# Moving the l2 sums, the state products and the triangular solve in a hand-written order of a hybrid decoder layer, and reordering the loads of the block inverse

## The chip, the cores and the metric

The kernel runs as one program on one core of a Trainium2 chip. The metric is the time of one execution on the device in microseconds (us); lower is better. The core has five engines that run side by side, each with its own queue of instructions in order: PE (TensorE, matmuls), ACT (ScalarE), DVE (VectorE), POOL (GpSimd) and SP (SyncE, which here only issues DMA transfers). They wait for each other through semaphores. An engine whose next instruction waits does nothing else meanwhile.

## The reference

One decoder layer for 512 prompt tokens and 8 sample tokens that share the weights, width 1024, float32 throughout:

```python
h = rmsnorm(x); proj = h @ w_in
o_a = a_u * causal_128x128_mix(rmsnorm(gelu(a_v)))          # branch A
q, k, v = split(silu(causal_conv4(qkv_pre)))                # branch B: gated DeltaNet, 8 heads of 128
q = l2norm(q) * 128**-0.5;  k = l2norm(k)
m = where(strict, (k*beta) @ k.T * decay, 0)
sol = triangular_solve(m + I, [v*beta, k*beta*exp(G)])      # unit lower triangular
o_b = rmsnorm(q*exp(G) @ S + (q @ k.T * decay) @ u) * silu(z);  S = S*gl + kd.T @ u
o_c = cross_attention(q_m, 256 memory tokens)               # branch C
x = x + (g_a*o_a + g_b*o_b + g_c*o_c) @ w_o
x = x + hier_moe(rmsnorm(x))                                # 4 groups of 8 experts, top 1 and top 2
y = rmsnorm(x)
```

Two lines matter here. The l2 norm needs the sum of squares of every token and head of q and k. And the solve: the kernel forms the inverse of the unit lower triangular matrix of a chunk (128 tokens here) explicitly, first of its 32x32 diagonal blocks, then merged to 64 and 128.

## The kernel before, in words

**The list of events.** `make_schedule` writes one list, `SCHEDULE`, of what happens in which order. Each engine's program walks the same list and issues its own part of each event, so the list sets the order on all five queues. Its backbone are the projection tiles: tile j is 128 columns of a weight block j//2 against all 520 tokens, 8 x 3 x 2 = 48 matmuls (each product is split in a high and a low part, hence 3, and the tokens in two halves, hence 2). Tiles 0 to 55 are the other projections, 56 to 79 the 24 q, k and v tiles (`QKV_TILE` = 56), 80 to 95 the gates gb and z (`GB_TILE` = 80), 96 on the output projection. The q/k/v tiles are issued in two parts and those from 80 in four, with small events between the parts: `put(j, ...)` places events after the second part's start, i.e. at the end of tile j, `gap(g, ...)` after quarter g of the tiles from 80 on, and the line with `("l2", t)` after the first half of a tile. `after` maps (tile, part) to the events that follow it.

**What stands around a tile.** For an even tile SP has loaded a weight block; ACT copies the high part of the next block (w_h, L1325), DVE subtracts for the low part (w_l, L1808). Behind a q/k/v tile t, ACT copies PSUM twice (xpad L1378, cacc L1381, which frees the PSUM unit), DVE adds three convolution taps (L1874), and ACT takes the Silu of tile t - 1 (L1387), with a table load before it where another function was used in between. POOL squares that Silu into l2sq (L1712). PE sums the squares over the channels with four small products, event l2(t) (L1183), and DVE copies the sums to ln_n (L2028). The slowest part of the l2 event on PE is that l2sq is its stationary operand, one load for each of the four products.

**PSUM.** Tiles use units 0 and 1 of four; the small events share units 2 and 3. The dictionaries after the schedule count for each event how many earlier users of its unit must have been released (`FREE_FROM`, `side_free`) and how many products must be done (`MM_FROM`, `side_mm`). `begin(ev)` waits for the unit, `mmed(engine, ev)` for PE's product of an event, `freed(engine, ev)` for its release. `l2` and `l2_s` are on unit 3, `rows` and `sd_bcast` on unit 2; `sd_state`, `sd_cols`, `kk`, `kq` and others take 2 and 3 in turn.

**The steps between tiles 69 and 97.** kk(n) forms the decayed k k^T for half the heads of a chunk (PE, then ACT's exponentials into `stage`, L1405, then DVE's product, L2054), SP stores it and a32(c) loads its diagonal 32x32 blocks. l2_s (L1197) is the l2 sum of the sample tokens, ln(1) and rows(1) make the decay rows of q (rows_b, L2047). sd_prep, sd_bcast (L1202), sd_state (L1214), sd_cols (L1222) and sd_u compute the sample tokens' step against their recurrent states; s_ring holds 4 of 8 heads' states at a time, and ACT copies each sd_state product to sd_raw (L1585), of which there is one buffer. `solve(a, b)` (L2064, L2067) are steps a to b - 1 of 31 on DVE, two instructions each, that invert all 32x32 blocks at once; after step 30 DVE writes the transposed copy inv_t (L2074). inv_store writes both to memory, t_load(c) loads the blocks of chunk c into two zeroed tiles, t_lo from `inv_rows[0]` and t_up from `inv_rows[1]` (L629), and mt4(c) (L932) is the first merge product; it needs both tiles (`t_loaded` at 128 per chunk) and m_t, loaded behind them.

## Time and profile before

| | us |
|---|---|
| median of three runs | 1442.82 |
| lowest and highest | 1439.95, 1443.5 |
| the profiled execution | 1442.82 |
| its span (first to last instruction) | 1440.6 |

Busy time in the profiled execution: PE 1295.3 us (90% of the span), its weight loads 1014.5, DVE 497.9, ACT 448.9, POOL 132.7. The mean granted clock of PE was 0.954 of full speed. The costliest group of instructions are the projection tiles' matmuls (L837): 3840 entries, 793 us. The experts run from about 891 us to the end, and for most of that time the 16 DMA engines move weights at about 430 GB/s.

How to read it: the rows below the change give times from the start of the span. "Busy" is the time in which an engine executed; the text in brackets at a row's end is how long the engine was idle before it and whose result ended that idle time. PEld are PE's weight loads, which overlap the matmuls. The page's slices of 36 us show PE nearly full up to 830 us with one weak place between 540 and 620 us, where its share of busy time and its clock both fall.

### The profile page before, as it was taken

The numbers are of one execution on the slowest core, as the hardware profiler recorded it, in microseconds if no ns is written. First come the engines' busy times: TensorE is split into PE (matmuls) and PEld (weight loads), VectorE is DVE, ScalarE is ACT, GpSimd is POOL, SyncE is SP. The second block draws the span as 40 slices with busy tenths as digits, with TensorE's granted clock in tenths as the row PEclk, the third lists the DMA queues.
The fourth block names the chain that finished last, engine by engine and source line by source line (L and its number), as shares of the span: only waits on it lengthen the run. The fifth ranks groups of instructions, "written<-read, shape, count | busy, mean of one in ns | idle before, by whom it ended". The sixth has DMA issues, their size and how long they took to land. (4 is left out here: it accounts for less than half of the span.)

```text
span 1440.6 us, 23838 instructions
## 1 busy us (share of the span) xinstructions
PE 1295.3 (90%) x10297; PEld 1014.5 (70%) x10297; DVE 497.9 (35%) x894; ACT 448.9 (31%) x769; POOL 132.7 (9%) x194
## 2 busy tenths in 40 slices
PE   3999998999999999899998964999999999999945
PEld 3999987888999987799997954445544454444534
DVE  6332333433356556724347566101010010100123
ACT  5432215432244565625554732110110101101011
POOL 2310000000222110101110110000000000000000
PEclk9999999999999999999998977999999999999965
DMA  5222229441442233331221834699999999999842
GB/s 204 89 88 90 88 88 342 162 176 54 168 133 89 78 96 136 77 98 55 75 85 55 322 144 176 265 427 427 431 432 429 432 430 430 430 427 431 361 112 75
DMA packets 65933, 313.61 MB, mean 218 GB/s; under 512 B 29730, under 2 KB 38306, under 8 KB 44099
## 3 DMA queue, kind: packets, MB, share of 16 engines
q1 hardware_dynamic: 63555, 308.27, 54.8%
q0 software_dynamic: 2304, 4.26, 0.8%
q8 instruction: 57, 0.93, 0.3%
q14 instruction: 17, 0.14, 0.0%
HBM read 295.80 MB, written 20.84 MB: 220 GB/s over the span
## 5 line engine op out<-in xcount | busy, mean ns | idle before, releaser
L837 PE MATMUL pp<-ht_h,w_h 128*128 128x260 f32 x1280 | 271.4, 294 | 9.1 <-DVE ht_l L1924 9.1
L837 PE MATMUL pp<-ht_h,w_l 128*128 128x260 f32 x1280 | 261.2, 286 | 0.0
L837 PE MATMUL pp<-ht_l,w_h 128*128 128x260 f32 x1280 | 260.9, 286 | 0.0
L837 PEld LDWEIGHTS pp<-ht_h,w_h 128*128 128x128 f32 x1280 | 201.3, 193 | 14.8 <-issue 14.2
L837 PEld LDWEIGHTS pp<-ht_l,w_h 128*128 128x128 f32 x1280 | 200.8, 192 | 0.0
L837 PEld LDWEIGHTS pp<-ht_h,w_l 128*128 128x128 f32 x1280 | 200.7, 192 | 0.0
L1808 DVE TENSOR_TENSOR w_l<-raw,w_h 128x2048 fp32r<-128x2048 f32 x52 | 121.2, 2330 | 101.6 <-ACT w_h L1325 101.4
L1012 PE MATMUL pp<-e_down,act_t 128*64 128x512 f32 x512 | 113.4, 596 | 18.5 <-ACT act_t L1653 18.5
L1002 PE MATMUL pp<-sel,h2p 104*128 104x128 bf16 x2040 | 119.1, 222 | 10.9 <-DVE sel L2309 10.9
L1002 PEld LDWEIGHTS pp<-sel,h2p 104*128 104x128 bf16 x2040 | 116.5, 99 | 11.0 <-DVE sel L2309 11.0
L1325 ACT ACTIVATE w_h<-raw 128x2048 fp32r<-128x2048 f32 x52 | 99.5, 1914 | 61.4 <-PE pp L837 57.8
L1012 PE MATMUL pp<-e_up,xt 128*64 128x512 f32 x512 | 113.1, 595 | 4.9 <-DMA e_up<-in_w_up 4.6
L1012 PE MATMUL pp<-e_gate,xt 128*64 128x512 f32 x512 | 112.6, 593 | 1.1 <-ACT xt L1641 1.1
L1012 PEld LDWEIGHTS pp<-e_down,act_t 128*64 128x64 f32 x512 | 35.3, 137 | 86.3 <-issue 64.0
L1012 PEld LDWEIGHTS pp<-e_up,xt 128*64 128x64 f32 x512 | 35.8, 137 | 81.3 <-issue 66.8
L2343 DVE TENSOR_SCALAR y_sb<-pp,slot_w 128x512 f32<-128x512 f32 x16 | 12.0, 751 | 223.7 <-PE pp L1012 223.7
L1641 ACT ACTIVATE xt<-pp 128x1024 f32<-128x1024 f32 x17 | 17.4, 1023 | 228.7 <-PE pp L1002 228.7
L1012 PEld LDWEIGHTS pp<-e_gate,xt 128*64 128x64 f32 x512 | 36.8, 137 | 73.6 <-issue 73.6
L1874 DVE SCALAR_TENSOR_TENSOR cacc<-xpad,params,cacc 128x512 f32<-128x512 f32 x72 | 62.2, 863 | 57.5 <-ACT cacc L1381 55.8
L2338 DVE TENSOR_TENSOR act_r<-pp,sg 128x512 f32<-128x512 f32 x16 | 11.1, 691 | 203.4 <-PE pp L1012 203.4
L1771 POOL TENSOR_TENSOR fill<-fill 128x1 f32<-128x1 f32 x48 | 16.8, 356 | 458.3 <-DVE y_sb L2343 299.0
L1650 ACT ACTIVATE sg<-pp 128x512 f32<-128x512 f32 x16 | 9.6, 597 | 141.1 <-PE pp L1012 141.1
(416 smaller groups left out, 1656.4 us busy)
## 6 DMA issues: line engine op xcount, KB each, us to landing
e_gate<-in_w_gate SPq DMA_DIRECT2D x16, 4096.0 KB, 19.8
e_down<-in_w_down SPq DMA_DIRECT2D x32, 2048.0 KB, 13.5
e_up<-in_w_up SPq DMA_DIRECT2D x16, 4096.0 KB, 22.6
raw<-in_w_blk SPq DMA_DIRECT2D x52, 1024.0 KB, 5.2
kv_ring<-in_cache_k SPq DMA_DIRECT2D x8, 1024.0 KB, 7.1
kv_ring<-in_cache_v SPq DMA_DIRECT2D x8, 1024.0 KB, 5.0
s_ring<-in_state_gdn SPq DMA_DIRECT2D x16, 512.0 KB, 5.7
yt<-y_rows SPq DMA_DIRECT2D x5, 832.0 KB
```

Source lines behind the costliest of these rows:

```text
L837: last = mm(dst, w_[:, k, cs], x_[:, k, ts], start=(k == 0 and q == 0), stop=(k == KD - 1 and q == 2))
L1002: last = mm(pp[0][:, k // 4, (k % 4) * 128:(k % 4 + 1) * 128], src[:, t, k * 128:(k + 1) * 128], sel[:, t, :, :], start=(i == 0), stop=(i ...
L1012: last = mm(out[rows], lhs[:, rows], w, start=start, stop=stop, skip_group_check=True)
L1325: fn(w_h[b % 2][:], raw[b % 3][:], ACT.Copy).then_inc(hi_ready, 1)
L1641: fn(xt[:].rearrange("p (a k) n -> p a (k n)", a=2), pp[0][:], ACT.Copy).then_inc(xt_ready, 1)
L1650: fn(sg[:], pp[1][:, 0, :], ACT.Silu).then_inc(silu_done, 1)
L1771: return tt(fill[:, 4 + i:5 + i], fill[:, 3:4], fill[:, 3:4], ALU.mult)
L1808: tt(w_l[b % 3][:], raw[b % 3][:], w_h[b % 2][:].bitcast(F32), ALU.subtract).then_inc(lo_ready, 1)
L1874: ins = stt(c_[:, 0:SEQ], x_[:, tap:tap + SEQ], param("w_conv", 4 * SLOT[t] + tap), c_[:, 0:SEQ], ALU.mult, ALU.add)
L2338: tt(act_r[:], pp[1][:, 1, :], sg[:], ALU.mult).then_inc(act_ready, 1)
L2343: ts_(y_sb[j][:, 512:], pp[2][:, 1, :], slot_w[j][:, 0:1], None, ALU.mult)\
```

## The change

Three things are edited. In the schedule, l2(t) is placed after the first half of tile 58 + t instead of 59 + t. Still in the schedule, the products sd_state(0) and (1) move from tiles 77 and 78 to 76 and 77, each now ahead of what stood before it; the 31 solve steps start at tile 78 instead of 77 and end in gap 4 instead of gap 3; conv_s(1) moves from gap 0 to gap 1 and sd_u from gap 1 to gap 4, behind the last solve step. Third, t_load: POOL clears t_lo first and then t_up, in the place where it cleared t_lo, without the earlier wait that was t_up's own; SP waits once for both and issues the eight loads of t_lo and t_up in turn.

```diff
     for t in range(2 * NH):
-        after.setdefault((QKV_TILE + t + 3, 0), []).append(("l2", t))
+        after.setdefault((QKV_TILE + t + 2, 0), []).append(("l2", t))
...
-    put(76, ("rows", 1))
-    put(77, ("sd_bcast",), ("sd_state", 0), ("solve", 0, 6))
-    put(78, ("sd_cols", 0), ("sd_state", 1), ("solve", 6, 11))
-    put(79, ("sd_cols", 1), ("solve", 11, 15))
-
-    gap(0, ("conv_s", 1), ("solve", 15, 18))
-    gap(1, ("sd_u",), ("solve", 18, 22))
...
+    put(76, ("rows", 1), ("sd_state", 0))
+    put(77, ("sd_bcast",), ("sd_state", 1))
+    put(78, ("sd_cols", 0), ("solve", 0, 5))
+    put(79, ("sd_cols", 1), ("solve", 5, 10))
+
+    gap(0, ("solve", 10, 13))
+    gap(1, ("conv_s", 1), ("solve", 13, 16))
...
+    gap(4, ("zero",), ("turn_v", 0), ("solve", 24, 31), ("sd_u",))
...
             def load_inverse(c):
 
-                sp.wait_ge(t_zero, 2 * c + 1)
-                for i, dst in ((1, t_up[c % 2]), (0, t_lo)):
-                    if i == 0:
-                        sp.wait_ge(t_zero, 2 * c + 2)
-                    for b in range(4):
-                        blk = slice(32 * b, 32 * b + 32)
-                        own = slice(32 * b + NH * c, 32 * b + NH * c + NH)
-                        sp.dma_start(dst[blk, :, blk], inv_rows[i, own].rearrange("h i k -> i h k")).then_inc(t_loaded, 16)
+                sp.wait_ge(t_zero, 2 * (c + 1))
+                for b in range(4):
+                    blk = slice(32 * b, 32 * b + 32)
+                    own = slice(32 * b + NH * c, 32 * b + NH * c + NH)
+                    sp.dma_start(t_lo[blk, :, blk], inv_rows[0, own].rearrange("h i k -> i h k")).then_inc(t_loaded, 16)
+                    sp.dma_start(t_up[c % 2][blk, :, blk], inv_rows[1, own].rearrange("h i k -> i h k"))\
+                        .then_inc(t_loaded, 16)
...
                 elif e == "t_load" and ev[1]:
                     n = ev[1]
-                    if n >= 2:
-                        mmed(pool, ("tr", n - 2))
-                    nc.gpsimd.memset(t_up[n % 2][:], 0.0).then_inc(t_zero, 1)
                     mmed(pool, ("tx5", n - 1))
                     nc.gpsimd.memset(t_lo[:], 0.0).then_inc(t_zero, 1)
+                    nc.gpsimd.memset(t_up[n % 2][:], 0.0).then_inc(t_zero, 1)
```

PE's queue in the middle of tile 58, before (w_h and w_l are the weight block's parts, ht_h and ht_l the tokens'):

```order
L837 MATMUL pp<-ht_l,w_h_183 128x260 x2
L837 MATMUL pp<-ht_h,w_l_181 128x260 x2
L837 MATMUL pp<-ht_h,w_h_183 128x260 x2
L837 MATMUL pp<-ht_l,w_h_183 128x260 x2
L837 MATMUL pp<-ht_h,w_l_181 128x260 x2
L837 MATMUL pp<-ht_h,w_h_183 128x260 x2
L837 MATMUL pp<-ht_l,w_h_183 128x260 x2
```

and with the change:

```order
L836 MATMUL pp<-ht_l,w_h_183 128x260 x2
L836 MATMUL pp<-ht_h,w_l_181 128x260 x2
L1182 MATMUL pp<-consts,l2sq_163 128x1 [waits l2_sq,side_free3]
L1182 MATMUL pp<-consts,l2sq_163 128x1 x3
L836 MATMUL pp<-ht_h,w_h_183 128x260 x2
L836 MATMUL pp<-ht_l,w_h_183 128x260 x2
L836 MATMUL pp<-ht_h,w_l_181 128x260 x2
```

The first l2 sum, l2(0), now stands in the middle of this tile, where there was none. Each of the other 15 has moved from the tile behind in the same way, and tile 74 has none left.

ACT's queue from tile 76's Silu to tile 79's first copy, before (sd_raw is the copy of an sd_state product, w_h the high part of block 40):

```order
L1387 ACTIVATE qkv<-cacc_160 128x512 [waits conv_sum]
L1378 ACTIVATE xpad_158<-pp 128x520 [waits conv_sum,ext_ready,conv_zero,tile_mm]
L1381 ACTIVATE cacc_160<-pp,params 128x520 [waits conv_silu]
L1387 ACTIVATE qkv<-cacc_159 128x512 [waits conv_sum]
L1585 ACTIVATE sd_raw<-pp 128x1024 [waits side_mm]
L1325 ACTIVATE w_h_182<-raw_177 128x2048 [waits tile_mm,raw_loaded1]
L1378 ACTIVATE xpad_157<-pp 128x520 [waits conv_sum,ext_ready,conv_zero,tile_mm]
L1381 ACTIVATE cacc_159<-pp,params 128x520 [waits conv_silu]
L1387 ACTIVATE qkv<-cacc_160 128x512 [waits conv_sum]
L1585 ACTIVATE sd_raw<-pp 128x1024 [waits side_mm]
L1378 ACTIVATE xpad_158<-pp 128x520 [waits conv_sum,ext_ready,conv_zero,tile_mm]
```

and with the change:

```order
L1386 ACTIVATE qkv<-cacc_160 128x512 [waits conv_sum]
L1584 ACTIVATE sd_raw<-pp 128x1024 [waits side_mm]
L1377 ACTIVATE xpad_158<-pp 128x520 [waits conv_sum,ext_ready,conv_zero,tile_mm]
L1380 ACTIVATE cacc_160<-pp,params 128x520 [waits conv_silu]
L1386 ACTIVATE qkv<-cacc_159 128x512 [waits conv_sum]
L1584 ACTIVATE sd_raw<-pp 128x1024 [waits side_mm]
L1324 ACTIVATE w_h_182<-raw_177 128x2048 [waits tile_mm,raw_loaded1]
L1377 ACTIVATE xpad_157<-pp 128x520 [waits conv_sum,ext_ready,conv_zero,tile_mm]
L1380 ACTIVATE cacc_159<-pp,params 128x520 [waits conv_silu]
L1386 ACTIVATE qkv<-cacc_160 128x512 [waits conv_sum]
L1377 ACTIVATE xpad_158<-pp 128x520 [waits conv_sum,ext_ready,conv_zero,tile_mm]
```

Both sd_raw copies are one tile further forward. The second stands before w_h of block 40 and before tile 78's copies, and it still needs sd_cols(0), which PE has behind tile 78.

DVE's queue from sd_bcast's copies on, before (inv_s and inv are the solve steps, w_l the low part of block 40, cacc tile 78's convolution, s_sv sd_cols(0)'s copies):

```order
L2093 COPY s_bc<-pp 128x128 [waits side_mm]
L2094 COPY s_qk<-pp 128x64
L2064 TENSOR_TENSOR inv_s<-a_115,inv 128x31 [waits zeroed,a32_loaded]
L2067 TENSOR_TENSOR inv<-inv,inv_s 128x31 [waits dve_chain]
L2064 TENSOR_TENSOR inv_s<-a_115,inv 128x60 [waits dve_chain]
L2067 TENSOR_TENSOR inv<-inv,inv_s 128x30x2 [waits dve_chain]
L2064 TENSOR_TENSOR inv_s<-a_115,inv 128x87 [waits dve_chain]
L2067 TENSOR_TENSOR inv<-inv,inv_s 128x29x3 [waits dve_chain]
```

and with the change:

```order
L2090 COPY s_bc<-pp 128x128 [waits side_mm]
L2091 COPY s_qk<-pp 128x64
L1805 TENSOR_TENSOR w_l_180<-raw_177,w_h_182 128x2048 [waits w_hi_ready]
L1871 SCALAR_TENSOR_TENSOR cacc_159<-xpad_157,params,cacc_159 128x512 [waits psum_free0]
L1871 SCALAR_TENSOR_TENSOR cacc_159<-xpad_157,params,cacc_159 128x512 [waits dve_chain] x2
L2098 COPY s_sv<-pp 128x8 [waits side_mm]
L2098 COPY s_sv<-pp 128x8 x7
L2061 TENSOR_TENSOR inv_s<-a_115,inv 128x31 [waits zeroed,a32_loaded]
```

The six solve steps that stood before w_l are gone from here; the first of the solve now stands behind tile 78's convolution and the s_sv copies.

## Rows read from the trace of the kernel before

**Rows 1.** view of stretches: us, busy us by engine, PE clock, DMA share, GB/s

```profile
401.00:519.00 118.00, 117.09 (x988) 116.08 (x987) 69.79 (x91) 57.37 (x84) 26.09 (x52) 1.00 0.29 93
519.00:625.00 106.00, 90.60 (x677) 83.65 (x675) 63.28 (x153) 54.91 (x107) 9.39 (x18) 0.90 0.35 108
```

**Rows 2.** PE's waits, 405 to 770 us: us in total, times, longest

```profile
PE pp L932 <- issue: 3.5, 1, 3.5
...
PE pp L1183 <- DVE small L2056: 1.4, 3, 0.5
```

**Rows 3.** timeline, ordinary tile: start, us, engine, line, instruction, idle before

```profile
425.90 0.61 ACT L1378 ACTIVATE xpad<-pp 128x520 f32<-128x520 f32 x1 [3.15 <-PE pp L837]
...
427.68 1.09 POOL L1712 TENSOR_TENSOR l2sq<-qkv 128x512 f32<-128x512 f32 x1 [0.80 <-ACT qkv L1387]
...
428.59 0.95 PE L1183 MATMUL pp<-consts,l2sq 128*128 128x1 f32 x8
```

**Rows 4.** timeline, tile with a table load, ACT and POOL

```profile
472.52 0.60 ACT L1378 ACTIVATE xpad<-pp 128x520 f32<-128x520 f32 x1 [1.64 <-PE pp L837]
...
475.73 1.24 POOL L1712 TENSOR_TENSOR l2sq<-qkv 128x512 f32<-128x512 f32 x1 [2.23 <-ACT qkv L1387]
```

**Rows 5.** timeline, PE, an l2 sum that waits

```profile
491.99 1.05 PE L1183 MATMUL pp<-consts,l2sq 128*128 128x1 f32 x8 [0.44 <-DVE small L2056]
```

**Rows 6.** timeline, PE, waits and the clock after; last a stretch

```profile
244.61 0.39 PE L818 MATMUL pp<-w_h,mem_h 128*128 128x256 f32 x1 [1.36 <-DVE mv L1851]
...
250.80 5.41 PE L1155 MATMUL pp<-mk,qc 128*128 128x256 f32 x16 [2.05 <-ACT dec_end L1470]
...
700.73 1.14 PE L969 MATMUL pp<-t_up,t_lo 64*64 64x64 f32 x16 [1.36 <-DVE small L2056]
...
702.70:705.80 3.10, 3.10 (x17) 3.10 (x16) 0.00 (x0) 1.14 (x7) 1.82 (x2) 0.50 0.00 0
```

**Rows 7.** timeline, tiles 75 to 77: PE, ACT, DVE

```profile
532.26 0.80 PE L1197 MATMUL pp<-s_sq,consts 128*128 128x128 f32 x2 [2.58 <-DVE ln_n L2028]
...
540.00 0.60 ACT L1378 ACTIVATE xpad<-pp 128x520 f32<-128x520 f32 x1 [4.29 <-PE pp L837]
...
544.44 2.17 ACT L1405 ACTIVATE stage<-pp,col_g 128x128 f32<-128x128 f32 x8
...
552.89 0.28 DVE L2047 CAST rows_b<-pp 96x128 bf16<-96x128 f32 x1
...
558.34 2.69 PE L1214 MATMUL pp<-s_ring,s_kq 128*32 128x512 f32 x16 [3.19 <-DVE s_qk L2094]
...
561.08 1.02 ACT L1585 ACTIVATE sd_raw<-pp 128x1024 f32<-128x1024 f32 x1 [4.97 <-PE pp L1214]
562.00 1.91 ACT L1325 ACTIVATE w_h<-raw 128x2048 fp32r<-128x2048 f32 x1
```

**Rows 8.** timeline, DVE from tile 78 to inv_t; first PE

```profile
567.63 1.04 PE L1222 MATMUL pp<-consts,sd_raw 128*128 128x128 f32 x8
...
564.01 2.29 DVE L1808 TENSOR_TENSOR w_l<-raw,w_h 128x2048 fp32r<-128x2048 f32 x1 [2.29 <-ACT w_h L1325]
...
569.05 2.33 DVE L1874 SCALAR_TENSOR_TENSOR cacc<-xpad,params,cacc 128x512 f32<-128x512 f32 x3 [2.75 <-ACT cacc L1381]
...
578.78 2.33 DVE L1874 SCALAR_TENSOR_TENSOR cacc<-xpad,params,cacc 128x512 f32<-128x512 f32 x3 [2.88 <-ACT cacc L1381]
...
591.14 0.27 DVE L2109 TENSOR_TENSOR s_u<-s_sv,s_bc 128x64 f32<-128x64 f32 x1
...
602.25 1.13 DVE L2074 COPY inv_t<-inv 128x1024 f32<-128x1024 f32 x1
```

**Rows 9.** timeline, the loads for c = 1: POOL, SP, PE

```profile
635.08 0.96 POOL L1743 MEMSET t_lo<- 128x1024 f32 x1 [42.57 <-PE pp L969]
...
636.06 1.78 SPq L629 DMA_DIRECT2D t_lo<-inv_rows  x4
...
641.12 1.89 PE L932 MATMUL pp<-t_lo,m_t 128*128 128x64 f32 x16
```

More of the change, by code:

```diff
@@ L163, in make_schedule @@
     put(74, ("ln", 1), ("l2_s",), ("sd_prep",))
-    put(76, ("rows", 1))
-    put(77, ("sd_bcast",), ("sd_state", 0), ("solve", 0, 6))
-    put(78, ("sd_cols", 0), ("sd_state", 1), ("solve", 6, 11))
-    put(79, ("sd_cols", 1), ("solve", 11, 15))
-    gap(0, ("conv_s", 1), ("solve", 15, 18))
-    gap(1, ("sd_u",), ("solve", 18, 22))
-    gap(2, ("solve", 22, 26))
-    gap(3, ("solve", 26, 31))
-    gap(4, ("zero",), ("turn_v", 0))
+    put(76, ("rows", 1), ("sd_state", 0))
[4 more added lines that the diff above has]
+    gap(1, ("conv_s", 1), ("solve", 13, 16))
+    gap(2, ("solve", 16, 20))
+    gap(3, ("solve", 20, 24))
+    gap(4, ("zero",), ("turn_v", 0), ("solve", 24, 31), ("sd_u",))
     gap(5, ("turn_v", 1), ("inv_store",))
@@ L1733, in _ @@
                     mmed(pool, ("l2", 2 * NH - 1))
+                    nc.gpsimd.memset(t_lo[:], 0.0).then_inc(t_zero, 1)
                     nc.gpsimd.memset(t_up[0][:], 0.0).then_inc(t_zero, 1)
-                    nc.gpsimd.memset(t_lo[:], 0.0).then_inc(t_zero, 1)
                     nc.gpsimd.memset(x_mid[:], 0.0).then_inc(zeroed, 1)
```

## The prediction, made before the changed kernel was run

> **What bounds the kernel now.** I first split the span with the view of stretches [rows 1]. From 401 to 519 us, where the q/k/v tiles run, PE is busy 117.1 of 118 us and its granted clock is 1.00. From 519 to 625 us it is busy 90.6 of 106 us with a mean clock of 0.90. So in this half of the kernel the time is PE's queue plus what PE waits for, and a microsecond of wait put into the first stretch has no idle time in front of it to vanish in. The list of PE's waits, read next, names the longest, 3.5 us at mt4(0) [rows 2]; the timeline gives two more of the weak stretch, 2.58 and 3.19 us [rows 7]. Everything after the mixers (router, experts) starts from PE's last tiles, so I take a shift of PE's queue at 770 us as a shift of the end.
>
> Times below are from the profiled execution. It took 1442.82 us (span 1440.6), which is also the median of the three runs, so differences are added to 1442.8. Differences under 0.3% (4.3 us) count as no change. "Tile 57" is PE's tile by the schedule's own number.
>
> **Part 1: the 16 l2 sums move one tile forward.** l2(t) reads l2sq(t), which POOL makes from the Silu of tile 56+t, and ACT computes that Silu behind its copies of tile 57+t. Before, PE comes to l2(t) in the middle of tile 59+t; now in the middle of tile 58+t, the tile that is running while ACT and POOL do this work. The two clocks to compare both start at ACT's xpad copy, call it X.
> - Ordinary tile [rows 3]: X = 425.90, l2sq ends at 427.68+1.09 = 428.77 = X+2.87. PE stands at the middle of the next tile at 428.59 = X+2.69 (the l2 there is now two sums old). Where a sum does wait, PE starts about 0.05 us after the release and its series takes 1.05 instead of 0.95 us [rows 3, 5]. So the wait costs 2.87+0.05-2.69+0.10 = 0.33 us. Ten sums are of this kind (t = 1 to 9 and 11): 3.3 us.
> - Tile with a table load before the Silu [rows 4]: X = 472.52, l2sq ends at 475.73+1.24 = 476.97 = X+4.45. The cost is 4.45+0.05-2.69+0.10 = 1.91 us. POOL's multiply has this late form four times (t = 0, 10, 13, 15): 7.6 us.
> - t = 12 and 14 come behind the decay blocks of four heads each, which occupy PE ahead of the tile, so their squares are ready; the small wait of 0.5 us on bank 3 that stands there before [rows 2, 5] stays.
> On DVE the copy of each sum (ln_n) also comes a tile earlier, behind that tile's w_l. Queued behind it is the tile's convolution, which needs the end of the tile, half a tile later, so nothing is late by it.
> Part 1 costs 10.9 us. Bounds: the ordinary kind 0 to 0.5 each, the late kind 1.7 to 2.0.
>
> The Trainium skill (ScalarE: Activation LUTs, "What ACT_TABLE_LOAD costs") puts a switch of table at 1.28 us for the load plus 1.38 us for a drain, an estimate of 2.66 us by that page. The rows of this case show less: POOL idles 2.23 us before its late multiply against 0.80 us before the ordinary one [rows 3, 4], 1.43 us more. By the page's sum each of the four late sums would cost 1.2 us more, 4.9 us in all; the rows decide.
>
> **The clock behind these waits.** After a wait of 2.05 us PE ran 16 matmuls in 5.41 us, and after one of 1.36 us there was a stretch of 3.1 us at a granted clock of 0.50, the 1.2 GHz level, from which it rose to 2.4 GHz again [rows 6]. 3.1 us at half speed costs 1.55 us. The waits of 0.44 us show no fall. The four late sums idle PE for about 1.7 us each, inside the range that did lower it; I take all four, 6.2 us. Bounds: 0 and 6.2.
>
> **Part 2: the state and solve steps.** I follow the queues from tile 74 with tile 73 held at its old time.
> - l2_s waited for DVE's ln_n copy, which stood behind the w_l of the same tile: 2.58 us [rows 7], plus a slow stretch of some 1.3 us, plus the third 0.5 us wait of an l2 [rows 2], while 0.9 us of l2 work [rows 3] has left tile 74. Tile 75 starts at about 528.8 instead of 532.7.
> - What follows is paced by ACT, not by PE: ACT idled 4.29 us for tile 75 [rows 7], finds it ready now, copies it that much earlier and reaches the kk exponentials 4.2 us earlier, 540.2 for 544.44. DVE's rows_b copy ends at 548.9 for 553.17.
> - sd_state(0) now stands directly behind rows(1) on the same bank pair, so PE waits for that rows_b copy: from about 543.3 (tile 76 done) to 549.0, 5.6 us. It replaces the 3.2 us wait behind sd_bcast [rows 7]. Queued behind it on PE is tile 77. Before, sd_state(0) and the tile behind it took 9.3 us together with their slow start (558.34 to 567.63 [rows 7, 8]); that gives 558.3, and sd_bcast (0.9), sd_state(1) (2.8) and tile 78 (5.8, 48 matmuls at the full clock as in rows 3's stretch) bring PE to 567.8 at the end of tile 78, against 567.63 before. PE's gain is used up here.
> - sd_state(1) is now copied by ACT before tile 78, and that copy waits for PE's sd_cols(0), which stands behind tile 78. So ACT is held through the whole of tile 78, with w_h of block 40 behind it in its queue, and DVE behind that with w_l. ACT resumes at 568.8, copies 1.02 us, splits 1.91 us [rows 7]; DVE resumes at 571.8. Before, DVE had that w_l and the first six solve steps (from 558.3 to 561.7, where its idle time before w_l begins: 3.5 us) done in this tile [rows 7, 8].
> - From there DVE has work without a gap. Before it took 39.4 us from w_l (564.01) to the end of inv_t (603.38), of which 2.75 and 2.88 us idle [rows 8]: 33.7 us of work. Add the 3.5 us of solve steps and take off the 1.8 us of sd_u (seven small instructions, the first in rows 8), which now follows inv_t: 35.4. inv_t ends at 607.3 instead of 603.38, 3.9 us later.
> - The waiting for the inverse ends the stage: inv_t, its store, the loads, then mt4(0), for which PE waited 3.5 us [rows 2]. PE is itself held longer before it (conv_s(1) on DVE is 4.2 us later, then turn_v(2); then s_norm behind kq on DVE), but comes to mt4(0) still about 1 us ahead of the data. mt4(0), and all behind it, is 3.9 us later.
> Bounds: 0 if ACT and DVE catch up, 7 if the late DVE also delays s_norm by the whole 7 us that its queue is behind there.
> Moving the a32 loads behind the state loads on SP costs nothing, as the solve that needs them now starts two tiles later. The state loads stand as far ahead of sd_state(1) as before, so no wait is added.
>
> **Part 3: the order of the zeroing and of the inverse loads.** For c = 0 all loads wait for inv_stored anyway. For c = 1 the t_up half (memset and 4 loads) was done ahead; now POOL clears t_lo (635.08 to 636.04) and t_up (0.9 more), and SP issues 8 loads instead of 4 (1.78 us per 4) [rows 9]. The last lands 1.8 us after its issue, at about 642.1, and mt4(1) stood at 641.12: 0.9 us. For c = 2 and 3 there is more room: 0. Bounds 0 to 2.7.
>
> **Sum.** 10.9+6.2+3.9+0.9 = 21.9 us; 1442.8+21.9 = 1464.7 us.
>
> **Rivals.**
> 1. The waits are as worked out but do not lower the clock. For it: a wait of 1.36 us at 243 us was followed by matmuls at full rate [rows 6]. Against it: the same length lowered it at 701 us. 1442.8+15.7 = 1458.5 us.
> 2. The lag is taken back in the weak stretch: ACT and DVE run ahead there while PE is late, so that the 3.5 us wait at mt4(0) [rows 2] and the new 5.6 us wait are taken up by what part 1 adds. Against it: ACT's xpad copy waits for PE tile after tile, so ACT and DVE are late with it. If those 9.1 us and the 3.9 of part 2 go, it is 1451.7 us; if the clock's falls go as well, 1445.5.
> 3. Faster. The place is l2_s at 532.26: the wait that goes there and its slow stretch (4.4 us), with the 3.2 us behind sd_bcast and 0.8 us of slow clock, are worth 8.4 us, 1434 us. It decides if POOL's squares stand ready at X+2.6 in every tile and rows_b is copied before tile 76 ends. The rows put the squares at X+2.87 and X+4.45.
> 4. Worse: POOL meets DVE on the squares, or ten small idle times keep PE's clock low over more of the 118 us. A tenth of that stretch at half speed is 10 us: 1475 us. The Trainium skill (SBUF — State Buffer, "SBUF: two separate sides") speaks for the first form: a GpSimd instruction and a VectorE one with two SBUF inputs share a port pair as a lock. Here the l2 squares end before DVE's w_l starts, so no price follows.
>
> **How the numbers follow.** Forecast 0.57 (its own range 1460 to 1469), rival 1 0.22, rival 2 0.09, rival 3 0.04, rival 4 0.08. Slower: forecast, rivals 1 and 4 and about half of rival 2, 0.91. No change: the other half, 0.05. Faster: 0.04. The range reaches down to 1453 (no fall of the clock, ordinary sums free, part 2 at 1) and up to 1471 (part 2 at 7, part 3 at 2).
>
> **What would show it.** PE's waits should list the l2 line with some 14 entries on POOL l2sq, 4 of them near 1.7 to 1.9 us, with the granted clock of 401 to 535 us under 1.00. The row of l2_s should have no wait, sd_state one of about 5.6 us on DVE rows_b, sd_raw on ACT a wait through tile 78, and inv_t should end some 21 us later than 603.38. It is wrong if the l2 line has no waits on POOL, or if mt4(0) comes less than 10 us later than at 614.81.

## The result and the profile after

| | before | changed |
|---|---|---|
| median, us | 1441.38 | 1462.38 |
| lowest and highest, us | 1439.86 to 1443.50 | 1461.36 to 1466.94 |
| profiled execution, us | 1442.82 | 1462.07 |
| its span, us | 1440.6 | 1459.9 |
| PE busy in it, us | 1295.3 | 1297.9 |

The ratio is 1.0155, with a 95% interval of 1.0137 to 1.0174: 22.3 us slower (19.7 to 25.1) on 1441.4. The two medians, of four executions each, differ by 21.0 us; the ratio takes in all 13 executions of the changed kernel on record, whose mean is 1463.8 us. The forecast was 1464.7 us. PE does the same work, 2.6 us more of busy time. The loss is waiting, which is why the first thing to read is the list of PE's waits, here of the changed kernel from 401 to 790 us (us in total, times, longest). Source lines stand 1 to 3 lower than before.

```profile
PE pp L891 <- ACT qkv L1523: 9.3, 1, 9.3
PE pp L1182 <- POOL l2sq L1711: 8.4, 13, 1.7
PE pp L1213 <- DVE rows_b L2044: 5.7, 1, 5.7
PE pp L1236 <- DVE small L2053: 3.4, 1, 3.4
PE pp L931 <- DMA t_up<-inv_rows: 2.2, 1, 2.2
PE pp L968 <- DVE small L2053: 1.4, 1, 1.4
...
PE pp L931 <- issue: 1.0, 1, 1.0
PE pp L1213 <- DMA s_ring<-in_state_gdn: 1.0, 1, 1.0
```

Two rows answer to [rows 2]: the wait at mt4(0) (L931, "issue") fell from 3.5 to 1.0 us, and the 0.5 us wait of the l2 line on a bank is listed once (0.4 us) instead of three times. In their place stand 8.4 us on POOL's squares, 5.7 us at sd_state(0), and 2.2 us at mt4(1). The 2.58 us wait of l2_s [rows 7] is gone.

Next, the stretches of [rows 1], changed kernel:

```profile
401.00:519.00 118.00, 110.83 (x885) 107.35 (x883) 63.13 (x83) 51.78 (x78) 22.55 (x48) 0.97 0.22 75
519.00:625.00 106.00, 85.27 (x664) 77.20 (x662) 65.29 (x152) 56.62 (x108) 13.16 (x20) 0.92 0.34 102
```

PE idles 7.2 us in the first stretch, where it idled 0.9.

To see where the time went I set marks into both timelines and counted from one point, ACT's first copy of the q/k/v stretch (tile 56's xpad). The changed kernel reached that point 2.95 us earlier (398.09 for 401.04), though nothing ahead of it was changed. Two rows of the stretches view show it, of before and then of the changed kernel, 200 to 300 us: the clock fell there in one execution and not in the other.

```profile
200.00:300.00 100.00, 94.37 (x722) 79.28 (x722) 39.07 (x56) 39.05 (x57) 0.46 (x1) 0.97 0.54 201
```

```profile
200.00:300.00 100.00, 93.95 (x753) 78.96 (x757) 39.11 (x57) 39.78 (x59) 0.47 (x1) 1.00 0.54 201
```

| mark | before | changed | later by, from tile 56 |
|---|---|---|---|
| tile 56's xpad | 401.04 | 398.09 | 0 |
| tile 73's xpad | 519.55 | 532.08 | 15.5 (0.9 of it is the l2 sum that now stands ahead of it) |
| inv_t begins | 602.25 | 619.80 | 20.5 |
| mt4(0) | 614.81 | 631.53 | 19.7 |
| mt4(1) | 641.12 | 658.90 | 20.7 |
| mt4(3) | 715.46 | 734.91 | 22.4 |
| span | 1440.6 | 1459.9 | 22.3 |

So part 1 cost 15.5 - 0.9 = 14.6 us, part 2 19.7 - 14.6 = 5.1 us, part 3 22.4 - 19.7 = 2.7 us, and behind mt4(3) nothing more was lost or won. These are differences of two single executions at marks. What stands at a mark holds the clock as well, and the clock of the kernel before was low behind its own mt4(0), which matters for part 3 (see the run without the third part below).

**Part 1 in the rows.** An ordinary sum (POOL's square, then PE), and a late one, changed kernel:

```profile
433.69 0.60 ACT L1377 ACTIVATE xpad<-pp 128x520 f32<-128x520 f32 x1 [5.34 <-PE pp L836]
...
435.48 1.08 POOL L1711 TENSOR_TENSOR l2sq<-qkv 128x512 f32<-128x512 f32 x1 [0.81 <-ACT qkv L1386]
...
436.71 1.02 PE L1182 MATMUL pp<-consts,l2sq 128*128 128x1 f32 x8 [0.16 <-POOL l2sq L1711]
...
480.64 1.02 PE L1182 MATMUL pp<-consts,l2sq 128*128 128x1 f32 x8 [1.73 <-POOL l2sq L1711]
```

POOL's squares are no later against xpad than in [rows 3] and [rows 4]; PE now comes to them too soon. Between two xpad copies lie 7.06 us where it was 6.66, so an ordinary sum costs 0.40 us. A tile with a late sum takes 8.63 us, 1.97 more than 6.66. Ten and four of these make 11.9 us, and one fall of the clock goes with the other 2.8: a granted clock of 0.51 over 7.00 us is 3.4 us of lost clock, and the 0.5 us wait of the next tile's sum is not there any more. That fall follows the third of the four late waits; the stretches behind the first, the second and the fourth show none (the clock is the third column from the end):

```profile
408.00:412.00 4.00, 3.55 (x30) 3.58 (x31) 2.37 (x2) 0.79 (x1) 0.30 (x1) 1.00 0.01 2
480.00:484.00 4.00, 3.36 (x28) 3.39 (x29) 2.37 (x2) 0.98 (x1) 0.49 (x1) 1.00 0.05 16
507.00:514.00 7.00, 7.00 (x35) 6.62 (x35) 0.17 (x1) 0.71 (x2) 0.04 (x1) 0.51 0.00 0
528.00:532.00 4.00, 3.96 (x33) 3.94 (x34) 0.17 (x1) 0.00 (x0) 0.00 (x0) 1.00 0.00 0
```

**Part 2 in the rows.** ACT's queue held by the second sd_raw copy, and DVE's held behind it:

```profile
561.31 3.64 PE L1213 MATMUL pp<-s_ring,s_kq 128*32 128x512 f32 x16 [5.69 <-DVE rows_b L2044]
...
582.55 1.03 ACT L1584 ACTIVATE sd_raw<-pp 128x1024 f32<-128x1024 f32 x1 [9.83 <-PE pp L1221]
...
585.41 2.29 DVE L1805 TENSOR_TENSOR w_l<-raw,w_h 128x2048 fp32r<-128x2048 f32 x1 [10.51 <-ACT w_h L1324]
...
619.80 1.08 DVE L2071 COPY inv_t<-inv 128x1024 f32<-128x1024 f32 x1
```

ACT copies the product of sd_state(1) only when PE has done sd_cols(0) behind tile 78; it stands idle for 9.83 us before that copy. From DVE's w_l at 585.41 to the end of inv_t at 620.88 it is 35.5 us without a gap.

**Part 3 in the rows.** Five of SP's eight issues for c = 1 (the second column is how long the issue itself took, not the transfer), and then PE at mt4(1).

```profile
652.40 0.33 SPq L626 DMA_DIRECT2D t_lo<-inv_rows  x1
652.77 0.45 SPq L627 DMA_DIRECT2D t_up<-inv_rows  x1
...
654.25 1.75 SPq L626 DMA_DIRECT2D t_lo<-inv_rows  x1
656.05 0.45 SPq L627 DMA_DIRECT2D t_up<-inv_rows  x1
...
657.04 0.45 SPq L627 DMA_DIRECT2D t_up<-inv_rows  x1
...
658.90 2.15 PE L931 MATMUL pp<-t_lo,m_t 128*128 128x64 f32 x16 [2.17 <-DMA t_up<-inv_rows]
```

One issue of the eight took 1.75 us where the others took 0.45. Of the 2.17 us of wait only 1.1 show at mt4(1) as lateness against the kernel before, and a fall of the clock from 660.5 to 664.5 brought 1.7 more until mt4(2).

### The profile page after: what moved, and what is told of

Its sections match the earlier page's. It is cut to its first block and busy times, and to the rows that moved or that the text cites. A ratio compares the mean times of both kernels' runs of the same rounds, so it can differ in the third digit from the quotient of the medians.

```text
span 1459.9 us, 23837 instructions
## 1 busy us (share of the span) xinstructions
PE 1297.9 (89%) x10297; PEld 1013.6 (69%) x10297; DVE 497.8 (34%) x894; ACT 448.7 (31%) x769; POOL 134.4 (9%) x194
```

## The experiments

Ratios are to the kernel before, timed beside each on the same chip (medians 1438.4 to 1439.9 us). Microseconds made of a ratio are that ratio times this median.

For every execution, profiled or not, the mean granted clock is on record. (1 - mean clock) times the span is called the lost clock below. For the kernel before it is 61.1 to 62.6 us in the mean of each of the four groups of 11 to 22 executions timed beside the experiments, for the changed kernel 71.1 us in the mean of 13. Among executions of one kernel, 1 us more of it goes with about 0.5 us more of time, so it is a sign of what the clock did and not a sum of microseconds to be added.

### The three parts one by one

The edits are those of the change, one part at a time on the kernel before.

> The kernel before with only the 16 l2 sums moved one tile forward; steps and loads as before. Theory: at the end of tile 73 the move has cost 10 x 0.40 + 4 x 1.97 = 11.9 us, and 0 to 6 us of slow clock, some 3 in the mean. With l2(15) out of tile 74, its ln_n copy no longer stands behind that tile's w_l, so l2_s loses its 2.58 us wait and the slow stretch behind it, and the solve (and mt4(0)) comes 4.3 us earlier for it. Net 14.6 - 4.3 = 10.3 us: about 1451.7 us. Rival 1 (the gain at l2_s is taken by another wait before mt4(0)): 14 to 15 us, about 1456. Rival 2 (the weak stretch takes the lag back, mt4(0) stays within 5 us of its old place): under 1446.

Measured: 1455.23 us, ratio 1.0115 (1.0099 to 1.0131), 16.6 us. The mechanism is there in the profile: tile 73 comes 15.0 us late, l2_s waits no longer, mt4(0) is 11.6 us late and mt4(3) 10.4, near the theory's 10.3. But the profiled execution was the fastest of four (1451.71; the others 1453.58 to 1457.71). By the time the theory missed: the interval, 14.3 to 18.9 us, leaves out its 10.3 and takes in rival 1's 14 to 15, though rival 1's reason is not in the profile. What the other three lost besides was not profiled; their mean clock is 0.949 to 0.954 against 0.955 in the profiled one. The lost clock is 69.0 us in the mean of the four and 65 in the profiled one, which points at more falls of the clock without showing where.

> The kernel before with only the state and solve steps moved. Theory: without the earlier l2(15), rows_b is copied at 553.2 as before, sd_state(0) starts there instead of at tile 76's end (548.4), tile 77 ends near 562.7, sd_state(1) (3.8 us with its wait for the states) and tile 78 near 573.3, ACT's second sd_raw copy starts near 574.3, w_l of block 40 near 577.2 and inv_t ends 35.5 us later at 612.7 instead of 603.4: plus 9 us, about 1450.6 us. So the part is dearer alone than in the changed kernel, where the l2_s gain pays 4 of it. Rival 1 (PE's order matters, not the held ACT queue): the 5.1 us that the two profiles showed between tile 73 and mt4(0), 1446.5. Rival 2 (nothing, all of the loss is in the l2 sums): 1441 to 1443.

Measured: 1444.41 us, ratio 1.0031 (1.0019 to 1.0042), 4.5 us. The waits are as the theory said, in the profile of this kernel:

```profile
PE pp L892 <- ACT qkv L1524: 9.2, 1, 9.2
PE pp L1214 <- DVE rows_b L2047: 4.7, 1, 4.7
PE pp L1237 <- DVE small L2056: 3.5, 1, 3.5
PE pp L1197 <- DVE ln_n L2028: 2.6, 1, 2.6
```

inv_t begins 8.0 us later than before, mt4(0) is 7.2 us late, mt4(3) 6.0. Behind l2_s the clock did not fall this time, which explains 1.4 us of the missing ones. The sign and the place hold; the price of 9 us was too high, and by the interval 6.0 is its upper end.

> The kernel before with only the new order of the zeroing and of the inverse loads. Theory: mt4(1) waits 2.2 us for the last t_up load where it did not wait, of which 1.1 us is lost, and the clock falls behind the wait for 1.7 us more: plus 1 to 2.7 us, 1442.4 to 1444.1. Rival (the wait seen is only there because PE and SP stand otherwise in the changed kernel, and here the loads land in time): no wait at mt4(1), 1441.4.

Measured: 1447.58 us, ratio 1.0044 (1.0030 to 1.0058), 6.3 us: more than either expected. In the profile the wait is 2.46 us and the fall behind it is long. First PE's row, then the stretch behind it:

```profile
642.56 1.69 PE L931 MATMUL pp<-t_lo,m_t 128*128 128x64 f32 x10 [2.46 <-DMA t_up<-inv_rows]
...
643.00:650.50 7.50, 7.50 (x39) 7.50 (x39) 1.37 (x3) 0.00 (x0) 0.00 (x0) 0.54 0.00 0
```

From mt4(0) to mt4(2) the kernel needs 5.8 us more than before, 2.5 up to mt4(1) and 3.3 behind it. The nine executions lie at 1441.6 to 1449.3 us, five of them within 0.9 us of 1447.6. So in this profile the wait is 2.5 us and the slow clock behind it 3.3. The lost clock is 66.3 us in the mean of the nine, 4.5 more than before, which fits: the clock's answer is the larger part.

### Inside part 3

```diff
 (kernel before, load_inverse only)
-                sp.wait_ge(t_zero, 2 * c + 1)
-                for i, dst in ((1, t_up[c % 2]), (0, t_lo)):
...
+                sp.wait_ge(t_zero, 2 * (c + 1))
+                for b in range(4):
...
```

> The kernel before with only the issue order of the inverse loads changed: t_up of a chunk is still cleared early, behind the transposes of two chunks ago, but SP issues all eight loads together behind the clearing of t_lo. Theory (two terms of about equal size, 0.96 us of later clearing and 1.8 us of four more issues, 2.46 us of wait in all with both): mt4(1) waits about 1.5 us, and the clock can still fall behind it: plus 3 to 5 us, 1443 to 1445. Rival 1 (the later clearing alone is the cost): under 0.5 us of wait, 1440. Rival 2 (the eight issues alone are): 2.4 us of wait as in the run with both, 1446 to 1448.

Measured: 1440.79 us, ratio 1.0018 (1.0005 to 1.0030), 2.6 us. PE waits 1.09 us at mt4(1) instead of 2.46, so the later clearing of t_up is a little over half of the wait (1.37 us, of which 0.4 is that the one long issue took 1.54 us here and 1.94 there) and the eight issues the rest. The theory had 1.5 us of wait and rival 1 under 0.5, rival 2 2.4; the wait speaks against both rivals. The time alone does not part them: its interval, 0.7 to 4.3 us, takes in the theory's lower end and rival 1's 1440 us.

> The changed kernel without its third part: the zeroing and the inverse loads as in the kernel before. Theory (in the profile of the changed kernel the third part cost 1.1 us of wait and 1.7 us of slow clock at mt4(1)): no wait at mt4(1), about 2.7 us less, ratio to the kernel before 1.0136. Rival (the third part costs what it cost alone, 6.3 us by its ratio of 1.0044, because its wait of 2.2 to 2.5 us brings a long fall of the clock more often than not): ratio 1.011, some 6 us less.

Measured: 1456.28 us, ratio 1.0131 (1.0116 to 1.0146), against 1.0155 for the changed kernel. The wait at mt4(1) is gone. The difference is 3.5 us; the theory's 2.7 and the rival's 6 both lie within the intervals of the two ratios, so the time does not decide. The profiles say more. From mt4(0) to mt4(1), in the kernel before, in the changed kernel, and in this one:

```profile
614.81:641.12 26.31, 26.31 (x212) 25.89 (x213) 5.03 (x9) 7.29 (x15) 0.96 (x1) 0.89 0.32 103
631.53:658.90 27.37, 25.20 (x212) 24.57 (x212) 5.04 (x9) 7.29 (x15) 1.85 (x2) 0.94 0.31 97
631.53:655.00 23.47, 23.47 (x212) 23.06 (x213) 5.04 (x9) 7.86 (x16) 0.96 (x1) 1.00 0.36 114
```

At the full clock the stretch takes 23.47 us. The changed kernel's 27.37 are that, the whole 2.17 us of wait, and some 1.7 us of slow clock ((1 - 0.94) x 27.37). The kernel before waited 3.55 us at mt4(0) and lost 2.9 us to the clock behind it ((1 - 0.89) x 26.31), which the changed kernel, waiting 1.00 us there, lost in part only. So all of the wait costs time, and the 1.1 us seen at the mark were 2.2 less what came back behind mt4(0). Behind mt4(1) this run needs 37.21 us to mt4(2) and the changed kernel 37.31, against 35.65 before: the clock fell in this one too (from 665 us), where there was no wait at mt4(1). So the 1.7 us there are not shown to be the third part's.

### Inside part 1

```diff
 (changed kernel)
-        after.setdefault((QKV_TILE + t + 2, 0), []).append(("l2", t))
+        after.setdefault((QKV_TILE + t + (3 if t in (0, 10, 13) else 2), 0), []).append(("l2", t))
```

> The changed kernel with the l2 sums of t = 0, 10 and 13 (three of the four behind a table load) back one tile later, and 15 left where the change put it. Theory: 3 x 1.97 = 5.9 us are saved, and the clock's fall behind one of them (2.8 us in the profile of the changed kernel) cannot happen: 1453.7 to 1456.5 us. Rival (the waits are not what costs, but the sums' place in the tile, so that all 16 cost alike): 3 x 14.6 / 16 = 2.7 us saved, 1459.7 us.

Measured: 1466.36 us, ratio 1.0181 (1.0165 to 1.0198): slower than the changed kernel, and both theories missed. PE's waits in this kernel, 401 to 535 us:

```profile
PE pp L1182 <- DVE ln_n L2025: 4.5, 3, 2.3
PE pp L1182 <- POOL l2sq L1711: 3.1, 9, 1.8
```

The three waits on POOL went, but each sum that was put back now stands right ahead of the next one, on the same PSUM unit, and that next one waits for DVE to have copied the first: 1.03, 1.15 and 2.29 us. The clock fell at each of these as behind the late sum that was left; over 401 to 535 us its mean is 0.92 where the changed kernel has 0.97. The lost clock of the five executions is 76.7 us in the mean against 71.1. I had counted what the move frees and not what it puts side by side.

```diff
 (changed kernel)
-        after.setdefault((QKV_TILE + t + 2, 0), []).append(("l2", t))
+        after.setdefault((QKV_TILE + t + 2, 1 if t in (0, 10, 13, 15) else 0), []).append(("l2", t))
```

> The changed kernel with the four l2 sums that stand behind a table load (t = 0, 10, 13, 15) put at the end of their tile 58 + t instead of its middle, half a tile (2.9 us) later; no sum shares its place with another, which was what broke the run with three sums moved by a whole tile. Theory (these four pay POOL's late square, 1.97 us each): the waits of 1.73 us go, up to 0.4 us each comes back where the next sum then waits for DVE's copy, and the clock's fall behind one of them goes too: 6.3 to 11 us less than the changed kernel, ratio to the kernel before 1.008 to 1.011, about 1453.5 us. Rival (the cost sits in the sums' four extra weight loads in the middle of a tile, wherever they wait): no difference, 1462 us.

Measured: 1455.06 us, ratio 1.0102 (1.0087 to 1.0118), 7.6 us less than the changed kernel by the ratios. Tile 73 comes 6.8 us earlier (the last of the four sums now stands behind this mark), mt4(0) 6.5. Tile 59 stands 1.2 us earlier against tile 56 than in the changed kernel, and tile 69 another 1.2: that is the wait of 1.74 us at the late sum and the 0.16 at the next, less the 0.92 that came back, with a rest of 0.2. The late sums do cost what their waits cost, and the rival falls. The clock fell here too, once, behind the wait of 2.18 us. The other waits that came back are 0.92 us twice, at the next sum, and two at the decay blocks, which share the unit, 2.18 and 1.52 us:

```profile
PE pp L867 <- DVE ln_n L2025: 3.7, 2, 2.2
PE pp L1182 <- DVE ln_n L2025: 1.8, 2, 0.9
PE pp L1182 <- POOL l2sq L1711: 1.3, 8, 0.2
```

### Inside part 2

```diff
 (changed kernel)
-    put(77, ("sd_bcast",), ("sd_state", 1))
-    put(78, ("sd_cols", 0), ("solve", 0, 5))
+    put(77, ("sd_bcast",))
+    put(78, ("sd_cols", 0), ("sd_state", 1), ("solve", 0, 5))
```

> The changed kernel with sd_state(1) back behind sd_cols(0) at tile 78, where the kernel before had it; sd_state(0), the solve steps and all else as changed. Theory (ACT's queue, held 9.8 us by the second sd_raw copy, is what delays w_h and w_l of block 40 and with them the solve): ACT splits block 40 behind tile 77's Silu, DVE's w_l starts at about 574.6 instead of 585.4, inv_t ends about 5 us earlier, mt4(0) and the end too: about 1457.5 us. Rival (PE's 5.7 us wait for rows_b at sd_state(0) is the cost, and it stays): 1462 us. A second rival: the solve, which starts behind sd_cols(0), is not moved by w_l, inv_t moves by under 1 us.

Measured: 1457.14 us, ratio 1.0105 (1.0086 to 1.0124), 7.2 us less than the changed kernel by the ratios. In the profile sd_state(0) still waits 5.70 us for rows_b, but ACT splits block 40 right behind tile 77's Silu, and DVE's w_l is no longer held:

```profile
577.52 1.92 ACT L1324 ACTIVATE w_h<-raw 128x2048 fp32r<-128x2048 f32 x1
...
579.72 2.28 DVE L1805 TENSOR_TENSOR w_l<-raw,w_h 128x2048 fp32r<-128x2048 f32 x1
```

From tile 73's xpad to mt4(0) it takes 94.6 us instead of 99.4: the 5 us of the theory. Neither rival fits. The same profile answers the question of the clock. All four late waits, again 1.73 to 1.74 us each, were followed by a fall, of half the length of the one in the changed kernel's profile:

```profile
410.00:414.00 4.00, 4.00 (x22) 4.00 (x22) 2.37 (x2) 0.06 (x1) 0.00 (x0) 0.57 0.00 0
485.50:489.00 3.50, 3.50 (x19) 3.48 (x18) 0.66 (x2) 0.09 (x1) 0.00 (x0) 0.51 0.02 5
512.50:516.50 4.00, 4.00 (x24) 3.71 (x22) 0.00 (x0) 0.29 (x1) 0.00 (x0) 0.57 0.00 0
533.00:537.00 4.00, 4.00 (x24) 3.63 (x23) 0.00 (x0) 0.71 (x2) 0.05 (x1) 0.57 0.00 0
```

### The wait at l2_s

Two ways to remove the 2.58 us of [rows 7] from the kernel before.

```diff
-        after.setdefault((QKV_TILE + t + 3, 0), []).append(("l2", t))
+        after.setdefault((QKV_TILE + t + (2 if t == 15 else 3), 0), []).append(("l2", t))
```

> The kernel before with only the last l2 sum, l2(15), one tile forward. Theory: it pays 1.97 us for its wait on POOL's late square, takes 0.5 us of wait out of tile 74 and removes l2_s's 2.58 us wait with the 1.8 us of slow clock behind it, and the chain to the inverse comes 2.5 us earlier: about 1437 us, unless the clock falls behind the new wait of 1.73 us (then about 1439). Rival (l2_s's wait is off the path, since ACT and DVE set the pace there): 1441 to 1442.

Measured: 1440.56 us, ratio 1.0001 (0.9989 to 1.0014), no change. The profile has l2_s without a wait and mt4(0) 2.4 us earlier, as the theory said, yet over twelve executions (1437.1 to 1444.2 us) nothing of it is left. The rival's reason is not what the profile shows. The new wait on POOL's square is 0.96 us here, not 1.73. In the profile itself the gain has shrunk from 2.4 us at mt4(0) to 1.2 at the end, and this execution had an unusually small lost clock (58 us, where the mean of the twelve is 63.9 and that of the kernel before timed beside it 62.6). So the profiled execution was a lucky one; what takes the rest is not shown.

```diff
-    put(74, ("ln", 1), ("l2_s",), ("sd_prep",))
+    put(74, ("ln", 1))
+    put(75, ("l2_s",), ("sd_prep",))
```

> The kernel before with l2_s and sd_prep one tile later, at the end of tile 75 behind its decay blocks; no l2 sum moved. Theory: the 2.58 us wait for ln_n and its slow stretch go from PE without a new wait, ACT takes tile 75 4.3 us earlier, and rows_b, the solve and mt4(0) follow: 4.3 us less, about 1435.3 us. Rival (sd_prep, now in front of tile 76's w_l on DVE and its roots in front of ACT's copy, holds rows_b back by as much): no change, 1439.6 us.

Measured: 1445.31 us, ratio 1.0037 (1.0024 to 1.0051), slower. The wait did not go but grew:

```profile
541.23 0.80 PE L1198 MATMUL pp<-s_sq,consts 128*128 128x128 f32 x2 [4.91 <-DVE small L2057]
```

Behind tile 75 stand the last decay blocks, the second of them on unit 3 as l2_s is, and it is free only when ACT and DVE have taken their results. It is the same mistake as with the three sums: a step moved without its unit.

### A version that beats both

The solve steps spread over DVE's idle time before tile 80, on the kernel before. The idle times are the 2.29, 2.75 and 2.88 us of [rows 8].

```diff
-    put(77, ("sd_bcast",), ("sd_state", 0), ("solve", 0, 6))
-    put(78, ("sd_cols", 0), ("sd_state", 1), ("solve", 6, 11))
-    put(79, ("sd_cols", 1), ("solve", 11, 15))
+    put(77, ("sd_bcast",), ("sd_state", 0), ("solve", 0, 9))
+    after.setdefault((78, 0), []).append(("solve", 9, 12))
+    put(78, ("sd_cols", 0), ("sd_state", 1), ("solve", 12, 19))
+    put(79, ("sd_cols", 1), ("solve", 19, 23))
...
+    gap(0, ("conv_s", 1), ("solve", 23, 26))
+    gap(1, ("sd_u",), ("solve", 26, 31))
```

> The kernel before with the 31 solve steps spread over DVE's idle times of tiles 77 to 79 and nothing else moved: 9 steps behind tile 77 instead of 6, 3 in the middle of tile 78, 7 behind it, 4 behind tile 79, 3 and 5 in the first two gaps. Theory (inv_t is paced by DVE's work from tile 77 on, and 7.9 us of idle time lie in it): inv_t ends some 7 us earlier, near 596, mt4(0) no longer waits 3.5 us, and the clock falls around it lose less: 3.5 to 6 us less than before, 1434 to 1436. Rival (the inverse's store and loads stand behind other transfers and their own waits on SP and POOL, so mt4(0) does not move): 1439 to 1440.

Measured: 1430.22 us, ratio 0.9942 (0.9922 to 0.9961), 8.3 us faster than before. inv_t begins 8.5 us earlier and mt4(0) comes 8.1 us earlier; the wait of 3.5 us at mt4(0) is gone and the one at L1236 halved:

```profile
PE pp L1213 <- DVE s_qk L2093: 3.2, 1, 3.2
PE pp L891 <- ACT qkv L1523: 2.6, 1, 2.6
PE pp L1196 <- DVE ln_n L2027: 2.6, 1, 2.6
PE pp L836 <- DVE mr_l L1895: 1.9, 2, 1.0
PE pp L1236 <- DVE small L2055: 1.4, 1, 1.4
```

The gain is over the 3.5 to 6 us expected, though the interval (5.6 to 11.2 us) still touches it. With the waits went slow clock: in the profiles, (1 - granted clock) summed from 395 to 800 us makes 10.2 us here and 18.8 us in the kernel before. That pair is a large one. Over all executions the lost clock is 57.1 us against 61.1, so how much of the 8.3 us it brought is not shown.

> The kernel with the spread solve steps and, besides, the last l2 sum one tile forward. Alone, the last sum was worth nothing that could be measured (ratio 1.0001), though its profile had mt4(0) 2.4 us earlier. Theory (what it gains on PE at l2_s was partly lost at mt4(0), where the inverse was late; that wait is gone in the spread kernel): 1 to 3 us less than the spread kernel, ratio to the kernel before 0.992 to 0.994. Rival (the sum's own wait and the chance of a clock fall behind it eat the gain as before): the spread kernel's ratio of 0.9942, within its interval.

Measured: 1430.59 us, ratio 0.9941 (0.9924 to 0.9958), the same as without it. mt4(0) stands 205.6 us behind tile 56's xpad, with the spread steps alone 205.7: what the earlier sum wins at l2_s (2.58 us) is waited away before mt4(0) even with the inverse in time. PE now waits 0.96 us on POOL's square, 0.2 for the states, 0.5 at the decay blocks and 0.7 more at L1236. The theory falls; both runs have intervals some 5 us wide, so 1 us either way could not be seen in the time.

## Why the prediction held, and where it did not

The total was 21.9 us forecast and 22.3 measured, but it is the sum of terms with errors of both signs. That it came so close is luck; that the loss is of this size and sits in these places is not.

| term | forecast | in the changed kernel's profile |
|---|---|---|
| 10 ordinary sums | 3.3 (0.33 each) | 4.0 (0.40) |
| 4 late sums | 7.6 (1.91) | 7.9 (1.97) |
| clock behind the late sums | 6.2 (4 falls) | 2.8 (1 fall) |
| state and solve steps | 3.9 | 5.1 |
| loads, c = 1 | 0.9 | 2.7 |
| sum | 21.9 | 22.5 (22.4 by the marks) |

- **The sums** held to 0.1 us each. PE waits where the forecast had it, 9 times 0.16 and 4 times 1.73 us in the list, and the run with the late sums half a tile later shows that these waits are the cost. The figure for a table switch in the Trainium skill (ScalarE: Activation LUTs, "What ACT_TABLE_LOAD costs") would have made it 3.1 us for each late one, an estimate; the tiles took 1.97, so the rows were the right thing to go by.
- **The clock behind them** is the step that was mis-sized in the profiled execution: the forecast took all four waits to lower it, by 1.55 us each. The profile of the changed kernel had one fall of four, more than twice the forecast's size (3.4 us of lost clock); that of its first part alone had two (507 to 511 and 527.5 to 531.5 us), that without the third part two as well, that with sd_state(1) back all four (1.7 us each). The waits are alike in all four. Up to tile 73 these falls go with 2.8 us here, about 3 in the first part alone and 5.6 with all four. So 6.2 us was the high end of a term that differs from execution to execution, and taking it whole hid the shortfall of the next two. One profile does not give this term, though: the two profiled executions have almost the same lost clock, 67.0 and 66.9 us, while the means over many are 71.1 and 61.1 to 62.6. The usual execution of the changed kernel loses more to the clock than its profile shows, and for it 6.2 us may well be nearer than 2.8. Rival 1 (no falls) missed as well, for this and because its sum of 15.7 us had the same two terms too small.
- **The steps** held in mechanism: sd_state(0) waited 5.7 us (5.6 forecast), ACT was held through tile 78, DVE needed 35.5 us from w_l to inv_t (35.4). inv_t ended 17.5 us later on the timeline and 20.5 later from tile 56 on, where some 21 was forecast, but of this 5.9 us came behind tile 73 instead of 3.9. ACT resumed 2.1 us later than forecast: 1.0 us for the wait of sd_state(1) on its states, which the forecast said would not be added, 0.7 us at rows_b, 0.4 us in sd_state(0) and its tile. Of these 0.8 us came back between inv_t and mt4(0). Not forecast at all was the 9.3 us wait at L891, for the beta products behind conv_s(1). It seems to have done no harm of its own, as PE still came to mt4(0) 1.00 us early: the three waits there, at L891, L1236 and mt4(0), were 2.84, 2.77 and 3.55 us before and 9.27, 3.43 and 1.00 us now, 4.5 us more together, which can be read as the same lateness of DVE seen from PE's side.
- **The loads** failed at the step "SP issues 8 loads instead of 4 (1.78 us per 4)". Eight took 5.1 us, since one of them took 1.75, and the wait was 2.17 us where 0.9 was forecast. The run without the third part shows that all of this wait costs time. The forecast also had no clock fall behind this wait, where it had one behind every late sum. That was not consistent: the part alone measured 6.3 us, and in its profile the fall was the larger share.
- **The remaining rivals.** The lag was not taken back in the weak stretch, and neither the faster case nor the clock held low over the ten small waits appeared: no fall stands behind a wait of 0.16 us. The first form of rival 4 looked only at w_l. POOL's square does meet DVE, at the convolution: its three taps take 2.98 us where the square of an ordinary tile falls into them and 2.33 where a late square only touches their end (the square then takes 1.24 us instead of 1.09). It is so in both kernels, so it is no cost of the change. The price of rival 4's second form was not what its own words give: a tenth of 118 us at half speed is 5.9 us by the rule used for the falls, not 10.
- **The range.** Its lower end comes to 1452.3 us by its terms. The two terms named for the upper end give 1468.9; 1471 needs the upper bounds of part 1 as well.

Open: the parts one by one add to 1.90% and together measure 1.55%. In the profiles they add (10.4, 6.0 and 4.5 us at mt4(3), 20.9 in all, against 22.4). Part of the gap is the yardstick: against the kernel before as timed beside the experiments (means 1438.6 to 1440.1 us), the changed kernel's mean of 1463.8 is 1.64 to 1.75% slower. What is left of it is no more than the intervals of the four ratios allow, and needs no interplay of the parts.

## What to carry to other kernels

Before a consumer is moved forward, measure when its producer ends against a mark that both share (here ACT's first copy) and when the consumer will arrive; two subtractions gave 0.33 and 1.91 us and the chip 0.40 and 1.97. Before any step is moved, look at what then stands next to it on the same buffer and on the engine that empties it: this decided the cost of sd_state(1), the three sums put back, and l2_s. And when an engine paces a chain, as DVE did the inverse, fill its idle times ahead of the chain instead of starting the chain later.

## What the runs showed of the hardware

- The same idle time of PE does not always lower its clock. Waits of 1.73 us at the same place were followed by a granted clock of 0.5 in one, two or four of four cases. A clock of 0.57 over 4.00 us is 1.7 us of lost clock, one of 0.51 over 7.00 us 3.4 us; these are the two sizes seen behind the waits, on top of the wait. The Trainium skill (TensorE: Matmul & The Clock Gate, "What's actually happening") says that one kernel runs a different number of slow matmuls from run to run at its start. In the middle of a kernel this case shows the like, though in profiles of different kernels: 1 fall and 4 falls behind the same four waits.
- A row of DMA issues on one queue is not even. In the six profiles where the eight small loads of c = 1 were issued in a row, seven took 0.33 to 0.46 us and one, the fifth, sixth or seventh, 1.23 to 1.94 us. The eight loads of c = 0 and 2 took 0.31 to 0.46 us each in all six, without a long one, and those of c = 3 had one (1.30 or 1.40 us) in three of the six. So it is not the count of loads that brings it; its cause is open.
